# One block for output projection and FFN, 1/rms applied late; stick breaking's queries computed with tokens stationary

## What was changed

`residual_projection` and `ffn` are no longer called for this span. `recent_middle`, one block, runs all 76 strips (8 of the output projection, 44 gate and up, 24 down) in one order through two buffers and six PSUM banks. The input of the gate and up strips is H times the gain, without 1/rms; VectorE multiplies 1/rms into each gate result, and into each down result before it is added to H. (The up result is left unscaled, so that a down result has one factor 1/rms missing.) The squares are taken and added on GpSimd, and one pair of matmuls sums them over the partitions, inside the first FFN strips. The first two strips are loaded during attention, whose working buffers move up by two tiles. `loads_too` loads eight pieces of the query weights, 128 features x 1024 columns each, behind the up strips of the second chunk, into the tail ring's places 0 to 7.

In stick breaking the queries of all heads are computed ahead of the pairs: tokens stationary, the eight pieces moving 512 columns at a time, through four split slots; two copies, eight transposes, and high and low parts for all pairs at once. The pairs then have two strips each. `beta` has three buffers instead of two, and the order on each engine is written anew. `PREFETCHED` is 13.

```diff
--- before.py
+++ after.py
+        self.at_strips = m.st + 2 * t
+        o = self.at_strips
...
             sp.wait_ge(first_in, 32)
+            for s in range(2):
+                sp.dma_start(m.W32[:, s, :, :], strip_of(w_out, s)).then_inc(w_loaded[s], 16)
...
+def recent_middle(nc, m, tag, span, w_out, w1, w3, w2, next_norm, loaded, retired, loads_too=None):
...
+    STRIPS = [("out", 0, i) for i in range(KT)]
+    for c, nf in enumerate(FFN_CHUNKS):
+        f0 = sum(FFN_CHUNKS[:c])
+        for i in range(nf):
+            STRIPS += [("gate", c, f0 + i), ("up", c, f0 + i)]
+        STRIPS += [("down", c, i) for i in range(KT)]
...
+            for s in range(2, N):
+                sp.wait_ge(low, s - 1)
+                sp.dma_start(m.W32[:, s % 2, 0:depth(s), :], source(s)).then_inc(loaded[s % 2], 16)
+                kind, c, i = STRIPS[s]
+                if loads_too and kind == "up" and c == 1:
+                    loads_too(sp, in_chunk(i))
...
+            def x_high(k):
+                act.wait_ge(drained, k + 1)
+                nc.scalar.activation(m.XH[:, k, cols], m.H[:, k, cols], ACT.Copy,
+                                     scale=m.gains[:, 1, k:k + 1]).then_inc(xh, 1)
+
+            def root():
+                act.wait_ge(summed, KT)
+                nc.scalar.copy(total_hi, total).then_inc(total_split, 1)
+                act.wait_ge(rooted, 1)
+                nc.scalar.activation(log, m.PS[:, 7, 0:n], ACT.Ln, bias=m.eps[:, 0:1], scale=1.0 / D).then_inc(rooted, 1)
+                act.wait_ge(rooted, 2)
+                nc.scalar.activation(rstd, log, ACT.Exp, scale=-0.5).then_inc(rooted, 1)
+
+            def gate(f):
+                s = at_strip["gate", [c for c in range(3) if ("gate", c, f) in at_strip][0], f]
+                act.wait_ge(drained, s + 1)
+                nc.scalar.activation(sil[f % 2], one[f % 2], ACT.Silu).then_inc(silu, 1)
+
...
+            output_high(0)
+            split_high(0)
+            for k in range(1, 4):
+                output_high(k)
+            split_high(1)
+            for k in range(4, KT):
+                output_high(k)
+            for s in range(1, N + 1):
+                split_high(s + 1)
+                kind, c, i = STRIPS[s - 1]
+                if kind == "out":
+                    x_high(i)
+                    if i == KT - 1:
+                        root()
+                elif kind == "gate":
+                    gate(i)
+                elif kind == "up":
+                    hidden_high(i, s - 1)
+                elif c == final:
+                    tile_square(i)
...
+            for k in range(KT):
+                pool.wait_ge(drained, k + 1)
+                dst = sq if k else total
+                nc.gpsimd.tensor_tensor(dst, m.H[:, k, cols], m.H[:, k, cols], ALU.mult).then_inc(squared, 1)
+                pool.wait_ge(squared, k + 1)
+                if k:
+                    nc.gpsimd.tensor_tensor(total, total, sq, ALU.add).then_inc(summed, 1)
+                    pool.wait_ge(summed, k + 1)
+                else:
+                    pool.sem_inc(summed, 1)
+
...
+            def drain(s):
+                kind, c, i = STRIPS[s]
+                dve.wait_ge(multiplied, s + 1)
+                if kind == "out":
+                    nc.vector.tensor_tensor(m.H[:, i, cols], m.H[:, i, cols], bank(s), ALU.add).then_inc(drained, 1)
+                elif kind == "gate":
+                    if i == 0:
+                        dve.wait_ge(rooted, 3)
+                    if i >= 2:
+                        dve.wait_ge(silu, i - 1)
+                    nc.vector.tensor_tensor(one[i % 2], bank(s), rstd, ALU.mult).then_inc(drained, 1)
+                elif kind == "up":
+                    dve.wait_ge(silu, i + 1)
+                    if i >= 2:
+                        dve.wait_ge(mlo, i - 1)
+                    nc.vector.tensor_tensor(prod[i % 2], sil[i % 2], bank(s), ALU.mult).then_inc(drained, 1)
+                else:
+                    j = KT * c + i
+                    if j >= 2:
+                        dve.wait_ge(residual, j - 1)
+                    nc.vector.tensor_tensor(scaled_out[j % 2], bank(s), rstd, ALU.mult).then_inc(drained, 1)
+                    dve.wait_ge(drained, s + 1)
+                    nc.vector.tensor_tensor(m.H[:, i, cols], m.H[:, i, cols], scaled_out[j % 2], ALU.add).then_inc(residual, 1)
...
+            for s in range(1, N + 1):
+                drain(s - 1)
+                split_low(s + 1)
+                kind, c, i = STRIPS[s - 1]
+                if kind == "out":
+                    x_low(i)
+                    if i == KT - 1:
+                        dve.wait_ge(total_split, 1)
+                        nc.vector.tensor_tensor(total_lo, total, total_hi.bitcast(F32), ALU.subtract).then_inc(total_split, 1)
+                elif kind == "up":
+                    hidden_low(i)
...
+            def ready(s):
+                pe.wait_ge(low, s + 1)
+                if s >= 6:
+
+                    pe.wait_ge(drained, s - 5)
...
+            for k in range(KT):
+                pe.wait_ge(xl, k + 1)
+                for s in (KT, KT + 1):
+                    if not k:
+                        ready(s)
+                    last = tile_products(s, k, m.XH, m.XL)
+                    if k == KT - 1:
+                        last.then_inc(multiplied, 1)
+                if k == KT - 3:
+                    pe.wait_ge(total_split, 2)
+                    nc.tensor.matmul(m.PS[:, 7, 0:n], m.ones[:], total_hi, start=True, stop=False)
+                    nc.tensor.matmul(m.PS[:, 7, 0:n], m.ones[:], total_lo, start=False, stop=True).then_inc(rooted, 1)
+            for s in range(KT + 2, N):
...
-PREFETCHED = 15
+PREFETCHED = 13
...
+    def strip_out(j, which):
+
+        return m.PS[:, (2 * j + which + 2) % 3, :]
...
+            def query_piece_high(k):
+                act.wait_ge(q_loaded, 16 * KT)
+                if k >= 4:
+                    act.wait_ge(q_taken, k - 3)
+                nc.scalar.copy(whi[k % 4][:], ring[k]).then_inc(q_piece_high, 1)
...
+            norm.high_parts(act, split)
+            for k in range(4):
+                query_piece_high(k)
             keys_high(0)
-            split(0, 2)
+            split(strip_index(1, 0))
             values_kept(0)
-            split(1, 0)
+            for k in range(4, KT):
+                query_piece_high(k)
+            queries_kept()
+            queries_high()
             for j in range(PAIRS - 1):
-                last_pair = j == PAIRS - 2
-                queries_high(j)
-                split(j + 1, 1)
+                if j:
+                    values_kept(j)
+                split(strip_index(j + 1, 1))
+                split(strip_index(j + 2, 0))
                 sigmoids(j, 0)
+                sigmoids(j, 1)
                 keys_high(j + 1)
...
+            for k in range(4):
+                query_piece_low(k)
+            split(strip_index(1, 0))
+            for k in range(4, 6):
+                query_piece_low(k)
             keys_low(0)
-            split(0, 2)
-            split(1, 0)
+            for k in range(6, KT):
+                query_piece_low(k)
+            queries_low()
             for j in range(PAIRS - 1):
                 last_pair = j == PAIRS - 2
-                queries_low(j)
-                split(j + 1, 1)
+                if j:
+                    keep_turned(j - 1, 1)
+                    keep_turned(j - 1, 2)
+                split(strip_index(j + 1, 1))
+                split(strip_index(j + 2, 0))
                 if j:
                     drain(j - 1)
                 keep_turned(j, 0)
                 weights(j, 0)
-                keys_low(j + 1)
-                split(j + 1, 2)
-                keep_turned(j, 1)
                 if last_pair:
-                    queries_low(j + 1)
+                    keys_low(j + 1)
                 weights(j, 1)
-                split(j + 2, 0)
+                if not last_pair:
+                    keys_low(j + 1)
                 if j >= 2:
                     mix_low_part(j - 2)
-                if last_pair:
-                    weights(j + 1, 0)
-                    weights(j + 1, 1)
-                keep_turned(j, 2)
                 if j >= 3:
                     piece_low(j - 3)
             j = PAIRS - 1
+            keep_turned(j - 1, 1)
+            weights(j, 0)
+            weights(j, 1)
+            keep_turned(j - 1, 2)
+            mix_low_part(j - 2)
...
+            def queries():
+                for k in range(KT):
+                    pe.wait_ge(q_piece_low, k + 1)
+                    hi, lo = whi[k % 4], wlo[k % 4]
+                    for n_, (x, w) in enumerate(((m.XH, hi), (m.XH, lo), (m.XL, hi))):
+                        for half in range(2):
+                            last = nc.tensor.matmul(query_psum(half), x[:, k, LAST.all], w[:, half, :],
```

(34 more changed lines are left out.)

324 lines of the change are left out of this document (227 added, 97 removed).

## What the kernel has to compute

```python
h = x
for i in range(2):
    a = _rmsnorm(h, mix_norm_g[i])                     # y = h * rsqrt(mean(h*h) + 1e-6) * g
    mix = _nsa_mixer(a, ...) if i % 2 == 0 else _stick_breaking_mixer(a, ...)
    h = h + mix                                        # both mixers end in  o @ w_out
    h = h + _swiglu(_rmsnorm(h, ffn_norm_g[i]), ffn_w1[i], ffn_w3[i], ffn_w2[i])
return _rmsnorm(h, final_norm_g)

def _swiglu(h, w1, w3, w2): return (silu(h @ w1) * (h @ w3)) @ w2      # 1024 -> 2816 -> 1024
# stick breaking, 16 heads of 64: q, k, v = split(h @ w_in, 3); z = (q/8) @ k.T, only earlier keys;
# a = sigmoid(z_j) * product of (1 - sigmoid(z_l)) over the later keys l; output a @ v
```

## Baseline

| | |
|---|---|
| median of 3 runs | 1042.81 us (1037.03 to 1051.95) |
| profiled execution | 1038.87 us, span 1037.2 us |
| busy | TensorE 929.9 us (90%), VectorE 659.0 (64%), ScalarE 544.2 (52%), GpSimd 183.6 (18%) |
| HBM read | 111.89 MB |
| mean granted clock of the slowest core | 0.955 |

### Profiler output for the unedited kernel

One profiled execution on the slowest core, in us unless ns is written; L12 is line 12 of the kernel. 1 busy time (PEld: TensorE's weight loads), 2 busy tenths in 40 slices (PEclk: granted clock), 3 DMA queues, 4 the chain that ended last, 5 costly groups with the idle time before them and its releaser, 6 DMA issues. The chain is left out here.

```text
span 1037.2 us, 15193 instructions; the slowest of 8 cores (1031.9 to 1037.2 us)
## 1 busy us (share of the span) xinstructions
PE 929.9 (90%) x5736; PEld 842.8 (81%) x5736; DVE 659.0 (64%) x1013; ACT 544.2 (52%) x920; POOL 183.6 (18%) x215
## 2 busy tenths in 40 slices
PE   4999999967989898996959999999986999889996
PEld 3878888966879787885849999999985998777775
DVE  5653532566979889884554444444455778668885
ACT  7343421445787777873453324333355555557765
POOL 4400000045665756440000000000000000100000
PEclk9999999966999999998969999999996999899998
DMA  8112141310000000002234444444435673349992
GB/s 245 49 58 85 62 129 41 114 26 2 1 8 2 8 1 1 1 2 82 82 101 135 150 150 147 152 144 147 141 79 170 225 220 135 102 152 316 316 314 80
DMA packets 41964, 113.44 MB, mean 109 GB/s; under 512 B 5652, under 2 KB 6200, under 8 KB 41888
## 3 DMA queue, kind: packets, MB, share of 16 engines
q1 hardware_dynamic: 40816, 110.74, 33.5%
q0 software_dynamic: 1072, 1.69, 0.7%
HBM read 111.89 MB, written 0.52 MB: 108 GB/s over the span
## 5 line engine op out<-in xcount | busy, mean ns | idle before, releaser
L144 PE MATMUL PS<-XH,WHI 128*128 128x320 f32 (+3 forms) x872 | 279.9, 339 | 46.2 <-DVE WLO L331 30.4
L144 PE MATMUL PS<-XL,WHI 128*128 128x320 f32 (+3 forms) x872 | 274.4, 333 | 0.0
L144 PE MATMUL PS<-XH,WLO 128*128 128x320 f32 (+3 forms) x872 | 273.9, 332 | 0.0
L326 ACT CAST WHI<-W 128x1024 fp32r<-128x1024 f32 (+1 forms) x129 | 132.7, 1029 | 178.8 <-PE PS L144 149.1
L331 DVE TENSOR_TENSOR WLO<-W,WHI 128x1024 fp32r<-128x1024 f32 (+1 forms) x129 | 156.6, 1214 | 96.8 <-ACT WHI L326 96.4
L144 PEld LDWEIGHTS PS<-XH,WHI 128*128 128x128 f32 (+1 forms) x872 | 168.5, 194 | 60.8 <-issue 24.2
L144 PEld LDWEIGHTS PS<-XL,WHI 128*128 128x128 f32 (+1 forms) x872 | 169.4, 194 | 8.9
L144 PEld LDWEIGHTS PS<-XH,WLO 128*128 128x128 f32 (+1 forms) x872 | 169.2, 194 | 8.8
L2399 ACT CAST rppr<-PS 128x384 fp32r<-128x384 f32 (+2 forms) x160 | 74.6, 485 | 36.5 <-PE PS L2755 34.4
L2622 DVE TENSOR_TENSOR rppr<-PS,rppr 128x384 fp32r<-128x384 f32 (+2 forms) x160 | 84.5, 558 | 13.8 <-ACT rppr L2399 12.9
L2610 DVE TENSOR_REDUCE rnmr<-PS 128x1 f32<-128x640 f32 (+3 forms) x80 | 76.7, 959 | 11.3 <-PE PS L2744 10.3
(11 more groups left out here) (316 smaller groups left out, 1692.0 us busy)
## 6 DMA issues: line engine op xcount, KB each, us to landing
W<-w SPq DMA_DIRECT2D x60, 512.0 KB, 3.4
lstridedr<-tail_w SPq DMA_DIRECT2D x60, 512.0 KB, 8.7
W<-sb_in SPq DMA_DIRECT2D x24, 512.0 KB, 4.8
W<-nsa_in SPq DMA_DIRECT2D x20, 512.0 KB, 3.6
lflatr<-tail_w SPq DMA_DIRECT2D x14, 512.0 KB, 8.6
H<-x SPq DMA_DIRECT2D x8, 512.0 KB, 11.8
W<-cmp_strips SPq DMA_DIRECT2D x8, 512.0 KB, 3.3
W<-nsa_out SPq DMA_DIRECT2D x8, 512.0 KB, 3.9
```

The costliest lines, as they stand in the source:

```text
L144: last = nc.tensor.matmul(out[:, span.psum(part)], w[:, k, :], x[:, k, part], start=(k == 0 and w is whi and x is xh), stop=(k == n - 1 an ...
L326: self.nc.scalar.copy(self.m.WHI[:, slot, 0:n, 0:cols], self.m.W32[:, slot, 0:n, 0:cols]).then_inc(self.high, 1)
```

## On the chip

Run time went down by 3.3%.

The changed kernel takes **1010.81 us** (median of four runs, 1009.73 to 1012.96), and the kernel before 1046.07 in the four runs it has by now. The ratio is **0.9673**, with a 95% interval of 0.9595 to 0.9751: faster by more than 2%. The profiled execution took 1009.73 us for a span of 1008.1; its slowest core is core 3, where before it was core 0.

A forecast was written before the change was run, and what follows sets the result against it. TensorE was nearly always busy within FFN and stick breaking, with loose time at the seams. 20.0 (middle) + 11.5 (stick breaking) - 0.5 (tail) = 31.0 gave 1007.9 from profiled 1038.87, 1011.8 against the median; forecast 1010, range 997 to 1024.

The forecast's parts named there:

- Start: Output projection's start: first two strips load during attention, so TensorE starts earlier, still at 1.2 GHz; gain 3.6 us.
- Norm to the third FFN strip: Seam from projection to FFN: 20.8 us before, 12.4 + 1.0 after, with TensorE stalls of 2.0 and 3.3; gain 7.4.
- The term for GpSimd: Projection's squares on GpSimd delay VectorE's subtraction at the seam: 1.0 us put, between 1 and 8 by order of starts.
- rival 3: Projection: GpSimd blocks VectorE at every strip, 7 us more, 1017; chance 0.06.
- Stick breaking's start: All queries computed ahead of the first scores: 5.1 us lost plus 0.9 for the clock; term -6.0.
- Five pairs: Steady stick-breaking pairs take 11.05 us instead of 13.98, VectorE having 0.4 to spare; gain 14.6.
- rival 1: Stick breaking: VectorE sets the pair, 13.4 us per pair walked without sliding; price 11.8, 1022; chance 0.14.
- Last pairs: Strip K7 to the addition of H: 32.2 us before, 26.0 plus 3.3 for the clock after; gain 2.9.
- Tail: Tail unedited, ring shrinks from 15 to 13 pieces, about 1 us of lead remaining; -0.5, bounds -6 to 0.
- Rival 4: Whole middle: weight strips arrive late, making the kernel slower than before, 1063; chance 0.04.
- Rival 5: Stalls of 2 to 3 us never drop the clock: 7 us faster, 1001; chance 0.04.
- These two DMAs delay nobody: Attention: loading the first two strips there delays nobody, since SP carries only two small tables then; no cost put.

The follow-up runs named there:

- experiment 2: Changed kernel with its first two weight strips loaded inside the new block instead of during attention: 1012.79 us, one run.
- experiment 3: Changed kernel without GpSimd's squares and additions for seven of the eight output tiles (1/rms then wrong): 1009.21 us in its profiled execution.
- experiment 9: Changed kernel with the second pair's value strip moved between the turning of the queries and the first scores: 1006.78 us.
- experiment 6: Changed kernel with VectorE's copy of the turned values made three times instead of once in five pairs: five pairs 60.00 us in place of 54.93.
- experiment 4: Kernel before with a ring of 13 pieces in place of 15, nothing else: tail 119.10 us against 118.96.
- experiment 5: Changed kernel with a ring of 9 pieces instead of 13: 1016.08 us, tail 125.49 in place of 120.15.
- experiment 1: New projection and FFN block alone, with the kernel before's stick breaking and ring of 15, no query loads along the FFN: 1022.52 us, ratio 0.9799.

## Review

### Why the prediction was right, and where it was not

The forecast, 1010 with its terms of 20.0, 11.5 and -0.5, met the result, 1010.81. Over eight cores the terms are 19.7, 11.8 and -1.2: the two large ones hold, by the mechanism that the prediction gives, and the tail's is 0.7 off. Several small steps missed, and some of the closeness is luck. The sum proper was 1007.9 for the profiled execution, which took 1009.73. On the two slowest cores attention took back 3.8 us that no term held, and stick breaking gave 2.6 more than predicted, because core 0 of the kernel before was one of those that lose the clock in the last pair; that these two nearly cancel is chance. Point by point:

- **Start, 3.6.** The early load is worth 3.5 (experiment 2), and the half-speed start is kept.
- **Strips, 7.6.** From the first product at 482.95 to the first FFN strip at 513.84 they take 30.9 on core 3, 30.4 predicted: 2.7 us over eight strips of 3.52, where 2.2 were put for the half-speed start.
- **Norm to the third FFN strip, 7.4.** Measured 8.1 (20.8 before, 12.7 after, 513.84 to 526.51). Walked queue by queue it gave stalls of 2.0 and 3.3; they are 2.08 and 2.83. The term for GpSimd was mis-sized: 1.0 put, 0.07 measured (experiment 3). It came from the input stage, where a GpSimd addition runs from 13.74 to 16.18 and the VectorE subtraction of 14.55 waits for it; here VectorE starts first. The Trainium skill, "SBUF — State Buffer", section "Who interferes with whom", says that the two exclude each other, and that the order of issue decides who is blocked; the traces agree (0.55 becomes 1.16). The blocked time fell where there was slack, and rival 3 fell with it.
- **Pairs of the FFN, 1.9, and the end, -0.5.** From the third strip to the last sum 234.0 became 232.9 on the slowest cores: 1.1, 1.4 predicted.
- **Stick breaking's start, -6.0.** By its own mark, the start of strip K2, -6.1 over eight cores. (The -6.8 of the table is marked at the second pair's scores, which now stand behind two products and not one; and 821.4 less 816.2 is 5.2, where the sum has 5.1.) The total hides misses that cancel. The step that was too small is the clock, "priced 1.7 to 3.4: I put 0.9": on core 3 it is at 0.50 from 796.0 to 802.8, which costs some 3.4 us (an estimate, half of 6.8). Against that, the pieces' products end 30.0 us after the last sum where the walk has 31.1 (806.8 less 775.7, both from that sum's last matmul), and of the walk's two stalls for the queries' parts only the first came, 2.34 us for the 2.7 put. That stall and its slow stretch are what experiment 9 gains 4.5 to 4.8 us from.
- **Five pairs, 14.6.** Measured 14.9; a pair takes 10.99 (11.05 walked). VectorE's 0.4 us to spare are 0.17, ahead of the second head's turn (experiment 6). That was thin: rival 1 was one copy away.
- **Last pairs, 2.9.** Measured 3.0 from strip K7, 3.7 from the last full pair's scores. The wait for the last keys was seen coming (3.5; 3.04 measured) with its clock. Before's own half-speed stretch there was booked from core 0 alone, and it is not on all cores (below).
- **Tail, -0.5.** Measured -1.2, and the step named the wrong cause. The ring of 13 costs 0.1 (experiment 4); VectorE's late pieces behind the new order of the last pair cost 0.8. The lower bound of -6 belongs to a ring of about 9 (experiment 5). Two signs named for being right did not come: pieces land in 11.7 us in place of 11.2 (medians of the cores, averaged), not sooner, and ScalarE does wait for them, up to 2.0 us on a core. The Trainium skill, "HBM Reference", section "Specifications (TRN2)", gives a core about 358 GB/s; the 354 that a piece per 1.48 us needs would, as an estimate from it, leave next to no lead to regain. The trace agrees that there is none: in each 20 us from 920 to 980 core 3 moves 322 to 332 GB/s, with its DMA engines at 1.00 or more of their time.
- **Rival 4**, late weight strips. Its sign came, its price did not. In the second chunk, where the queries load, strips land in 3.9 to 4.7 us (medians of the cores) against 3.3 to 3.5 without these loads, and ScalarE waits for them 2 to 15 times on a core, against 0 to 2 times in experiment 1. TensorE stands 0.7 us in all on core 1 in this stretch, and nothing on the others, so the delay stayed within the slack. ScalarE's waits on the changed kernel's core 5, 595 to 660 us (sum, times, longest):

```profile
ACT WHI L2895 <- DMA W<-w: 32.9, 15, 2.7
```

- **Rival 5**, stalls of 2 to 3 us never drop the clock: fell. After 2.34, 2.83 and 3.04 us it was at 0.50 on all eight cores of the changed kernel. (By the forecast of 1010 its 7 us give 1003, not 1001.)
- **"These two DMAs delay nobody".** Open. On the slowest core attention ended 3.84 us later than before, which is more than the start term gives back, and which no term held. In the three kernels that load the strips late, attention, from its first table's DMA to the first cast, takes 258.9 to 261.9 us on 24 cores. In the eleven that load them early it takes 262.3 to 264.1 on 14 of 88 cores, in nine of the eleven executions on one core at least, and the slowest core is the time. The extra time is the clock's: on 13 of these 14 it is at 0.50 for 37.5 to 41.0 us of attention, and on all other cores for 23.9 to 34.2. On such a core the clock dips late in attention, long after the two strips have landed (windows, changed kernel, core 3, then core 0):

```profile
380.00:420.00 40.00, 35.97 (x262) 33.49 (x261) 36.74 (x80) 29.72 (x62) 25.50 (x28) 0.96 0.00 1
```
```profile
380.00:420.00 40.00, 34.91 (x260) 31.91 (x259) 37.15 (x81) 31.46 (x65) 27.55 (x30) 1.00 0.00 1
```

I can't say whether the early load brings these dips or chance does: nine executions of eleven against none of three is a hint, and one profile per kernel can't settle it. If it does, the start term is worth nothing on the slowest core.

### What to carry to other kernels

A change that takes work away moves the waits, and each new one costs its length and, often, more at half clock: 5.3 us for a stall of 3.04, 4.5 to 4.8 for 2.34, 6.5 for 2.08 and 2.83 together. So after the gain, list TensorE's waits of over 2 us, and ask of each which queue holds the awaited instruction behind one that isn't urgent: four such changes here, nearly all of them reorderings, gave another 18 us. A share of busy time is not a reserve: walk the list, or add a dummy instruction at the place in question and see what comes of it.
